# Two decoder layers with a top-2-of-8 expert layer: the downs of expert chunks 4 to 6 in one run, and the sums of returned rows elsewhere

### What is the reference?

```python
def swiglu(h, w_gate, w_up, w_down):
    return (jax.nn.silu(h @ w_gate) * (h @ w_up)) @ w_down

logits = xf @ router_w                       # 256 rows, 8 experts
top_logit, top_idx = lax.top_k(logits, 2)
gates = jax.nn.softmax(top_logit, axis=-1)
# rows sorted by expert into blocks of 128; each block through its expert
yb = lax.map(lambda xb, e: swiglu(xb, w_gate[e], w_up[e], w_down[e]), blocks)
x = x + segment_sum(y * gate, token)         # each row gets back two weighted rows
```

### Which lines change?

A new function says which downs follow gate and up of chunk c. Up to chunk 4 the order is as before. No downs follow chunk 5; those of chunks 4 and 5 follow chunk 6, and those of chunk 6 come last, as before. So a block ends gate 5, up 5, gate 6, up 6, down 4, down 5, down 6, on every engine and in every block. The SiLU of chunk 6 and its product with up now stand behind the splits of down 4, not behind those of down 5. Of the eight sums, one each stays in chunks 3 and 4, at the end; three each stand in chunks 5 and 6, between and behind the splits of their gates and ups.

```diff
--- before.py
+++ after.py
@@ -338,14 +338,19 @@
                 sources += [down_v[:, 2 * i:2 * i + 2, :] for i in range(DENSE_DN)]
         assert len(sources) == MOE0
 
+        def downs_after(c):
+
+            if c == E_CH - 2:
+                return ()
+            return (c - 2, c - 1) if c == E_CH - 1 else (c - 1,) if c > 0 else ()
+
         def expert_pieces():
 
             order = []
             for c in range(E_CH + 1):
                 if c < E_CH:
                     order += [("gate", c, 0), ("gate", c, 1), ("up", c, 0), ("up", c, 1)]
-                if c > 0:
-                    order += [("down", c - 1, 0), ("down", c - 1, 1)]
+                order += [("down", d, h) for d in downs_after(c) for h in range(2)]
             return order
 
         ORDER = expert_pieces()
@@ -1083,12 +1088,13 @@
                         pe.wait_ge(y_saved, b)
                     if c == E_CH and last_block:
                         down_by_columns(c - 1)
-                    elif c > 0:
+                    else:
                         down = few_down if last_block else expert_down
-                        down(c - 1, 0)
-                        if c == E_CH - 1:
-                            turn_hidden(c)
-                        down(c - 1, 1)
+                        for d in downs_after(c):
+                            down(d, 0)
+                            if d == E_CH - 2:
+                                turn_hidden(c)
+                            down(d, 1)
 
             gather()
             expert_block(0, True)
@@ -1358,9 +1364,9 @@
                         hi_of("gate", c, 0)
                     if c < 2:
                         hi_of("gate", c, 1)
-                    if c > 0:
+                    if 0 < c < E_CH:
                         silu(c - 1)
-                    elif not first:
+                    elif c == 0 and not first:
                         output_rows(b)
                     if 2 <= c < E_CH:
                         hi_of("gate", c, 1)
@@ -1376,9 +1382,13 @@
                                  ps[:, 7, :].rearrange("p (f r) -> p f r", r=P)[:, :, 0:FEW]).then_inc(eh_hi, 1)
                         else:
                             copy(both(he_hi[:, (c - 1) % 2]), ps[:, 7, :]).then_inc(eh_hi, 1)
-                        if c < E_CH:
-                            hi_of("down", c - 1, 0)
+                    if c == E_CH:
                         hi_of("down", c - 1, 1)
+                    for d in downs_after(c) if c < E_CH else ():
+                        hi_of("down", d, 0)
+                        hi_of("down", d, 1)
+                        if d == E_CH - 3 and c == E_CH - 1:
+                            silu(c)
                     if first and c == 1:
                         scale_rows()
                     if c == E_CH and not last_block:
@@ -1900,22 +1910,31 @@
                     if not (first and AT[(kind, c, half)] < SPL):
                         split_lo(dve, MOE0 + AT[(kind, c, half)], b)
 
+                def hidden(c):
+                    dve.wait_ge(esilu_done, b * E_CH + c + 1)
+                    V.tensor_tensor(hid[:, c % 2, :], sil[:, c % 2, :], ps[:, 2 + c % 2, :], ALU.mult).then_inc(ehid_done, 1)
+
                 for c in range(E_CH + 1):
                     if c < E_CH:
                         lo_of("gate", c, 0)
                     if c < 2:
                         lo_of("gate", c, 1)
-                    if c > 0:
-                        dve.wait_ge(esilu_done, b * E_CH + c)
-                        V.tensor_tensor(hid[:, (c - 1) % 2, :], sil[:, (c - 1) % 2, :], ps[:, 2 + (c - 1) % 2, :],
-                                        ALU.mult).then_inc(ehid_done, 1)
+                    if 0 < c < E_CH:
+                        hidden(c - 1)
+                    returned = last_block and c in (E_CH - 2, E_CH - 1)
                     if 2 <= c < E_CH:
                         lo_of("gate", c, 1)
+                    if returned:
+                        add_rows(*((0, 1, 0) if c == E_CH - 2 else (1, 0, 1)))
                     if c < E_CH:
                         lo_of("up", c, 0)
+                        if returned:
+                            add_rows(*((0, 1, 1) if c == E_CH - 2 else (1, 1, 0)))
                         lo_of("up", c, 1)
                     else:
                         lo_of("down", c - 1, 0)
+                    if returned:
+                        add_rows(*((1, 0, 0) if c == E_CH - 2 else (1, 1, 1)))
                     if c > 0:
                         dve.wait_ge(eh_hi, b * E_CH + c)
                         if last_block:
@@ -1945,15 +1964,15 @@
                         rows_before_last()
                     if first and c == 5:
                         few_columns()
-                    returned = last_block and 3 <= c < E_CH
-                    if returned:
-                        add_rows((c - 3) // 2, (c - 3) % 2, 0)
-                    if 0 < c < E_CH:
-                        lo_of("down", c - 1, 0)
-                    if c > 0:
+                    for d in downs_after(c) if c < E_CH else ():
+                        lo_of("down", d, 0)
+                        lo_of("down", d, 1)
+                        if d == E_CH - 3 and c == E_CH - 1:
+                            hidden(c)
+                    if c == E_CH:
                         lo_of("down", c - 1, 1)
-                    if returned:
-                        add_rows((c - 3) // 2, (c - 3) % 2, 1)
+                    if last_block and c in (3, 4):
+                        add_rows(0, 0, c - 3)
                     if c == E_CH and not last_block:
                         gathered(b * 2 + 2)
 
```

### What did one profiled run look like?

The page is one execution under the profiler, slowest core; times in us unless marked ns, Lnnn a source line. Parts: engine busy times, 40 slices in busy tenths (PEclk is TensorE's granted clock), DMA queues, the critical chain, the costliest instruction groups (busy, mean ns, idle before and its releaser), DMA issues.

```text
span 1397.7 us, 19128 instructions
## 1 busy us (share of the span) xinstructions
PE 1378.7 (99%) x7313; PEld 1169.6 (84%) x7313; DVE 1138.0 (81%) x876; ACT 932.9 (67%) x751; POOL 35.7 (3%) x53
## 2 busy tenths in 40 slices
PE   9999999999999999999999999999999999999996
PEld 8888999889888888888888888888888888888774
DVE  6866565556857998988888888898889889889997
ACT  5555443445555777777777777777777777777775
POOL 0010000000010020000000000000000000000200
PEclk9999999999999999999999999999999999999998
DMA  9734985556434999999999999999999999999993
GB/s 333 272 111 148 391 328 188 188 174 196 156 97 157 343 379 395 396 394 397 386 394 395 355 384 394 378 367 389 394 348 394 393 369 377 387 394 354 397 393 157
DMA packets 191038, 448.78 MB, mean 321 GB/s; under 512 B 8515, under 2 KB 11274, under 8 KB 190986
## 3 DMA queue, kind: packets, MB, share of 16 engines
q1 hardware_dynamic: 189162, 441.74, 86.4%
q0 software_dynamic: 1616, 5.77, 1.1%
q10 hardware_dynamic: 208, 0.54, 0.1%
HBM read 429.67 MB, written 18.36 MB: 321 GB/s over the span
## 4 chain that ended last, share of the span: by engine, by line
PE 87%; DVE 7%; DMA 2%; issue 2%; ACT 1%; SPq 1%; DVEq 0%; ACTq 0%
PE ps L551 81%; DVE w_lo L386 5%; PE ps L1010 2%; DMA raw<-in_expert_w_up 1%; ACT w_hi L381 1%; PE ps L682 1%; DMA raw<-in_w_in 1%; PE ps L713 0%; PE ps L969 0%; DVE xs L1876 0%; PE ps L736 0%; PE ps L671 0%; PE ps L640 0%; PE ps L980 0%; DVE hid L1910 0%
## 5 line engine op out<-in xcount | busy, mean ns | idle before, releaser
L386 DVE TENSOR_TENSOR w_lo<-raw,w_hi 128x2048 fp32r<-128x2048 f32 x401 | 914.6, 2290 | 185.1 <-ACT w_hi L381 183.7
L381 ACT ACTIVATE w_hi<-raw 128x2048 fp32r<-128x2048 f32 x400 | 766.3, 1918 | 298.1 <-PE ps L551 273.3
L551 PE MATMUL ps<-w_hi,xe_hi 128*128 128x512 f32 x896 | 244.8, 395 | 0.0
L551 PE MATMUL ps<-w_lo,xe_hi 128*128 128x512 f32 x896 | 240.6, 390 | 0.3 <-DVE w_lo L386 0.2
L551 PE MATMUL ps<-w_hi,xe_lo 128*128 128x512 f32 x896 | 240.0, 390 | 0.0
L551 PEld LDWEIGHTS ps<-w_lo,xe_hi 128*128 128x128 f32 x896 | 167.6, 188 | 37.7 <-DVE w_lo L386 2.9
L551 PEld LDWEIGHTS ps<-w_hi,xe_lo 128*128 128x128 f32 x896 | 168.2, 188 | 35.9
L551 PEld LDWEIGHTS ps<-w_hi,xe_hi 128*128 128x128 f32 x896 | 164.5, 188 | 31.8
L551 PE MATMUL ps<-w_lo,he_hi 128*128 128x512 f32 x448 | 121.4, 392 | 2.3 <-DVE w_lo L386 2.0
L551 PE MATMUL ps<-w_hi,he_hi 128*128 128x512 f32 x448 | 121.1, 391 | 0.1
L551 PE MATMUL ps<-w_hi,he_lo 128*128 128x512 f32 x392 | 104.8, 389 | 0.0
(11 more groups left out here) (264 smaller groups left out, 960.7 us busy)
## 6 DMA issues: line engine op xcount, KB each, us to landing
raw<-in_expert_w_gate SPq DMA_DIRECT2D x112, 1024.0 KB, 7.4
raw<-in_expert_w_up SPq DMA_DIRECT2D x112, 1024.0 KB, 7.7
raw<-in_expert_w_down SPq DMA_DIRECT2D x112, 1024.0 KB, 7.5
raw<-in_w_in SPq DMA_DIRECT2D x23, 1024.0 KB, 6.0
raw<-in_dense_w_gate SPq DMA_DIRECT2D x11, 1024.0 KB, 7.3
raw<-in_dense_w_up SPq DMA_DIRECT2D x11, 1024.0 KB, 7.9
raw<-in_dense_w_down SPq DMA_DIRECT2D x11, 1024.0 KB, 5.0
raw<-in_w_out SPq DMA_DIRECT2D x8, 1024.0 KB, 6.0
```

The source lines that it names most:

```text
L381: nc.scalar.activation(half_of(w_hi, n), raw[:, n % RAW, :], ACT.Copy).then_inc(hi_ready, 1)
L386: nc.vector.tensor_tensor(half_of(w_lo, n), raw[:, n % RAW, :], half_of(w_hi, n).bitcast(F32), ALU.subtract).then_inc(lo_ready, 1)
L551: return pe.matmul(o, stationary, moving, start=start, stop=stop, skip_group_check=True)
```

### How fast was the old version?

| | |
|---|---|
| median of three runs | 1401.13 us (1399.85 to 1401.54) |
| the profiled execution's own time | 1400.03 us |
| its span in the profile | 1397.7 us |
| TensorE matmuls busy | 1378.7 us, 99% |
| VectorE busy | 1138.0 us, 81% |
| ScalarE busy | 932.9 us, 67% |
| weight loads of the experts | 336 pieces of 1024 KB |
| mean traffic over the span | 321 GB/s |

### What happened to the run time?

Run time stayed within half a per cent, up by 0.26%.

The changed kernel takes 1404.1 us (median of 13 runs, 1402.64 to 1405.94) against 1400.44 us for the kernel before (13 runs, 1398.42 to 1402.85). The ratio is 1.0026 with a 95% interval of 1.0017 to 1.0035, some 3.7 us slower. The profiled execution took 1404.3 us, its span 1402.0 us, 4.3 us more than before.

What follows compares the result with a forecast made beforehand. Seven blocks were taken as bound by TensorE, the last by weight stream and VectorE together; zero for the seven and +1.6 - 0.5 - 0.4 = +0.7 us for the last gave 1401.8 us, range 1399.0 to 1404.5.

Steps and rivals of the forecast that it cites:

- the term that was worked out, +0.7 us in the last block: Last block: +1.6 us of sums, -0.5 of removed lag, -0.4 of VectorE wait saved, called in the noise.
- There the change only reorders equal work ... so I price these blocks at zero: Seven full blocks: bound by TensorE, busy 116.00 of 116.00 us; PSUM banks and hidden-state buffers free early enough, cost zero.
- The rival: Seven full blocks: a new repeating TensorE wait, 0.8 us each, giving 1407 us; slower by over 0.2% had chance 0.15.
- +1.6 for the moved sums: Last block, behind chunk 4: VectorE gets 1.6 us more sums and the six downs give no time to catch up.
- -0.5 for the lag they take away earlier: Last block, chunks 3 and 4: taking out one sum each only removes a VectorE lag of some 0.5 us.
- -0.4 for the early hidden product: Last block's end: TensorE's 2.49 us wait shrinks, but only VectorE's 0.44 us wait before the last split counts.
- +1.1: Last block: the moved sums' +1.6 us together with the -0.5 us of lag removed in chunks 3 and 4.
- the 16 us taken for VectorE "without sums": Last block: a chunk of six weight pieces streams in 16.0 us; VectorE without sums is busy 13.36 of 16 us.

### Why the prediction had the right sign and missed the main term

The prediction gave 1401.8 us and "no measurable change", with a range to 1404.5. The kernel took 1404.1 us, 1.0026 times the kernel before: slower by a little more than 0.2%. The interval of the ratio is 1.0017 to 1.0035. The time is inside the range and the sign is right, but the main term was missing, and that the time came to lie inside is luck: the term that was worked out, +0.7 us in the last block, is not what made the 3.7 us, and the upper end was not drawn for a loss in the full blocks, which were put at zero.

**The main cause.** The change takes the downs of chunk 4 away from between up 5 and gate 6. On ScalarE the SiLU of chunk 5 stands between the splits of gate 6's two pieces, and it needs TensorE to be done with up 5. With two downs in between, TensorE was done by then, and the SiLU started with no wait. Now ScalarE stands idle 3.08 us ahead of it, and the second gate piece behind it is split too late: TensorE waits, and a full block takes 119.07 us instead of 118.51, from VectorE's first hidden product (SiLU times up) in one block, the mark, to that in the next. Seven blocks lose 3.9 us in the trace ahead of the last one. With the second gate piece split ahead of the SiLU of chunk 5 (and of VectorE's product), and nothing else changed, the block is back at 118.51 us and the kernel takes 1400.31 us instead of 1404.1; the ratio to the kernel before is then 1.0003 (0.9994 to 1.0012). With the new order and the sums put back where they were, the loss stays: 1405.05 us, 1.004 (1.0026 to 1.0054).

**The step that failed: "There the change only reorders equal work ... so I price these blocks at zero".** I looked at buffers, and they were free. What was not looked at is what stands in front of what in ScalarE's own sequence. A wait there holds back everything behind it, also work that is ready: the second gate piece waited for an operation that has nothing to do with it. That it was ready shows where it was put ahead of the SiLU: its split then started 74.42 us after the block's mark, not 77.64. The Trainium skill says of this, in "TensorE: Matmul & The Clock Gate", section "Architectural detail: the array is 16× 32×32, not 1× 128×128", that the queues of ScalarE and VectorE are strictly first in, first out. The trace agrees, with 5.51 us of splits that start at 1246.37, only once the SiLU that waited 3.08 us had gone ahead. The kernel before already had the rule that was needed: for chunks below 2 it splits the second gate piece ahead of the SiLU, and there no downs stand between up 0 and gate 1 either. At that SiLU, of chunk 0, ScalarE waits 0.80 us in every block behind the first, and TensorE is still busy 116.00 of 116 us. The change made the same neighbourhood in chunk 6 and did not extend the rule.

**The rival was named, and priced near.** The way to 1407 us was "a new TensorE wait that repeats in the seven full blocks", at 0.8 us each. It came, at 0.56 us each. I gave slower a chance of 0.15 without looking for such a wait, which the line "silu(c - 1)" and the order of pieces would have shown.

**The last block.** The sum was +1.6 for the moved sums, -0.5 for the lag they take away earlier, -0.4 for the early hidden product: +0.7 us. From the hidden product of chunk 2 of the last block to the start of VectorE's last split it took 66.06 us before (1314.57 to 1380.63) and 66.53 after. With the sums alone moved it was 67.47, +1.41, where the prediction has +1.1; with the new order free of the wait and the sums put back, 65.43, -0.63, where it has -0.4. That looks like both terms, but it doesn't show them. The part of the block ahead of that product took between 29.4 and 31.2 us in six kernels whose instructions are the same there, and it was shortest, 29.41 us against 30.62 before, where the rest was longest. Over both parts, from the hidden product of chunk 0 to the last split, the sums alone add 0.19 us (96.88 against 96.69) and the free order takes away 0.07 (96.62). Each is from one profile. In times, the sums alone gave 1401.24 us, ratio 1.0009 (1.0000 to 1.0018), and the new order free of the wait, with the sums put back, 1399.64 us, ratio 0.9998 (0.9989 to 1.0007): the signs fit the forecast, but both intervals reach 1, and the sizes are not shown. One reading was wrong, though no term hangs on it: the 16 us taken for VectorE "without sums", busy 13.36 us, hold a sum, at 1323.03, and 2.5 us of waits. Six splits of 2.29 us, a hidden product of 0.68 and a low part of 0.42 make 14.8 us per chunk without sums.

**What remains open.** Whether the new place on ScalarE alone would do, without moving VectorE's split ahead of its product too, was not tried. In the changed kernel VectorE waited 1.12 us behind that product for the high part from ScalarE, which speaks for ScalarE as the one that counts, but does not show it.

### What carries over to other kernels?

When pieces of a pipeline change places, go through each engine's own sequence and ask of every operation that waits for another engine how much work now lies between its producer and itself, and what ready work stands behind it; free buffers do not help an engine that is stuck at the head of its sequence. Where an operation must wait, as the SiLU here, put the preparation of the next pieces ahead of it, as far as the buffers allow. In a loop, a wait of half a microsecond counts by the number of rounds: price the body that repeats before the tail that runs once.

### What was not expected of the hardware?

In the changed kernel ScalarE was busy only 66% and VectorE 81% of the span, and the slack did not absorb one late start per block. With three buffers for split weights, a stop of 3.08 us at the SiLU left TensorE, which takes 2.72 us per piece (three groups of four matmuls 0.907 us apart), short by 0.56 us. A stop of 0.80 us at the same SiLU, one piece later, cost it nothing.
